# A float32 expert layer on one core: first table split 768 / 1280, selection moved forward, masked sums in column tiles

## The chip, the cores and the metric

The kernel runs on one core of a Trainium2 chip, as one program. The metric is device time in microseconds (us) of one execution. The engines are TensorE (PE), VectorE (DVE), ScalarE (ACT), GpSimd (POOL) and SyncE (SP). SP issues the plain DMAs and POOL the indirect ones that gather rows. Each engine runs its own instructions in order and waits on semaphores.

## The reference

256 tokens of width 2048 pass through two attention blocks (retention, then latent attention), a third block with two kinds of attention, and an expert layer (PEER). All is float32. The change touches only the expert layer:

```python
q = (xt @ w_query).reshape(T, 8, 2, 128)
scores = einsum('thpc,hpnc->thpn', q, sub_keys)      # 128 keys per half
vals, idx = top_k(scores, 16)
cand = vals[..., 0, :, None] + vals[..., 1, None, :]  # 16 x 16 per head
top_vals, top_c = top_k(cand, 16)                     # 128 experts per token
experts = i1 * 128 + i2;  gates = softmax(top_vals)
hdn = gelu(einsum('ted,td->te', expert_down[experts], x))
y = einsum('te,ted->td', gates * hdn, expert_up[experts])
```

Each of the two expert tables has 16384 rows (128 x 128) of 2048 floats. Each token uses 128 rows of each.

## The kernel before

**Two halves of a table.** A row of the first table (`down`) is cut at column `D1` = 896, one of the second (`up`) at `D2` = 1024. The columns before the cut are worked densely: PE multiplies every expert by every token (or every expert's coefficients by its row), and the parts that were not chosen are masked away. The columns behind the cut (`G1C` = 1152 and `G2C` = 1024) are gathered, 128 experts' rows (one per token of a tile) with each indirect DMA. There are two tiles of 128 tokens and 128 choices, so 256 such row sets per table; "row n" below is row set n.

**Query projection and selection.** PE works the query weights in 32 units, 8 for each of 4 groups of 512 columns (`PQW + 8 * g + u`, L2553 on). A unit is 24 matmuls: weights are split into two float32r parts, ACT makes the first (L729), DVE the second (`step`, L1244), up to four units ahead. `sel_scores(t, g)` (L2540 on) multiplies the queries of group g and tile t by the keys and ACT copies the result (`sel_copy`, L1077). DVE then selects: `top16` finds 16 values and their indices in 5 instructions, `select(t)` runs it over the 16 key halves and the 8 heads of a tile in two portions f of 4 heads, and writes the expert numbers (`chosen`, L1875) and the gate inputs (`gate_in`, L1880). It is a generator of 147 steps a tile. In units 17 to 31, 8 steps follow each odd unit; 9 more follow at once, so that the first portion (73 steps) is done. The remaining 221 steps are dealt out in the row loop, 5 before each row.

**First table, dense.** For each of 128 blocks SP loads `down_blocks[b]` (448 KB) into one of 4 buffers `sbuf[0]`, and PE multiplies it in 7 chunks of 128 columns by the 256 tokens (L2582). Every two blocks ACT stores the result in a table in SBUF (`DH1`, `DH`, L1119 and L1122). At pair 32 ACT first copies half of it (L1115) to where the early row buffers were; it waits for row 55 there.

**First table, gathered.** POOL issues 256 indirect DMAs (L714). Each waits for its buffer: rows 0 to 55 use 7 buffers (`abuf`), rows 56 to 255 use 4 (`bbuf`), which lie where the selection's scratch was, so row 56 (`EARLY`) waits for the whole selection (`gate_in`). The first waits for the query copy and for `chosen`. DVE multiplies each row set by the token's activations and sums (`tensor_tensor_reduce`, L1954), in program order.

**Picking.** When PE's dense results are all stored, the ones chosen are picked out, 4 tokens at a time, 32 groups q a tile: PE spreads the choices (`spread_`, L2595), ACT makes a mask (L1131, L1133), PE picks (`pick_rows`, L2613 and L2617), ACT copies (L1139), DVE multiplies by the other mask (`pick`, L1922), and PE adds over partitions into one PSUM bank (`add_picked`, L2627) with a column of ones in a window of zeros (`WINDOW`). The order on DVE is written out by hand: group q of the 64 comes right after row `PICK_AT[q]`, so from row 139 on. `hidden(t)` adds the picked and the gathered sums. From row 190 on (`HOT_AT`) DVE also makes the masks (L1944) with which PE builds (L2657) the coefficient table of tile 0 for the second table.

**Second table.** After row 255 come `hidden(1)`, `coefficients(1)` and the build of tile 1, beside the first rows of the second table; then 128 blocks of 512 KB against the coefficients on PE (L2708), beside 256 row sets on DVE (L1973).

Of the kernel before, what the change touches and what calls it, by code (L numbers as in the profile page):

```python
# [10 lines left out]
U32 = mybir.dt.uint32  # L11
# [5 lines left out]
D1, D2 = 896, 1024  # L17
# [3 lines left out]
RINGS = ((0, 7), (56, 4), (256, 6), (320, 7))  # L21
# [103 lines left out]
def build(nc, A, out):  # L125
    ctx = ExitStack()
    with ctx:
# [126 lines left out]
        XNT, HNG = at(144 * KB, 8, 256), at(144 * KB + 1792, 2, G1C)  # L254
# [31 lines left out]
        abuf = [at(HLS + G1C * i, G1C) for i in range(7)]  # L286
# [349 lines left out]
        PICK_AT = [139 + 7 * q // 5 for q in range(32)] + [185 + 2 * q for q in range(32)]  # L636
        HOT_AT = [190 + 2 * q for q in range(29)] + [248, 250, 251]


        def sync(sp):  # L640
# [16 lines left out]
            for b in range(256):  # L657
# [8 lines left out]
                if b == 130:  # L666
                    sp.wait_ge(*picked.at((1, 31)))
# [52 lines left out]
        def scalar(s):  # L720
# [16 lines left out]
            def turn(x, p, scale, bias, dst):  # L737
                T = TC_[p % 2] if x == "C" else flat(XNT[:, 2 * p:2 * p + 2, :]) if x == "E" and p < 4 else TT[p % 2]
# [341 lines left out]
            for g in range(4):  # L1080
                for u in range(8):
                    cast(PQW + 8 * g + u + 4)
                    if g == 2 and u == 1:
                        sel_copy(0, 0)
                        sel_copy(0, 1)
                for p in range(2):
                    s.wait_ge(*(used_up if p else first_bank).at(PQW + 8 * g + 7))
                    c = 4 * g + 2 * p
                    s.copy(flat(QT[:, c:c + 2, :]), bank[2 * (g % 2) + p]).then_inc(*query_copied.to((g, p)))
            for t in range(2):  # L1090
                for g in range(4):
                    if (t, g) not in ((0, 0), (0, 1)):
                        sel_copy(t, g)
# [135 lines left out]
        def vector(v):  # L1229
# [72 lines left out]
            def turn(x, p, scale, bias, dst):  # L1302
                T = TC_[p % 2] if x == "C" else flat(XNT[:, 2 * p:2 * p + 2, :]) if x == "E" and p < 4 else TT[p % 2]
# [528 lines left out]
            def select(t):  # L1832
                for f in range(2):
                    for hp in range(8 * f, 8 * f + 8):
                        if hp % 4 == 0:
                            v.wait_ge(*sel_copied.at((t, hp // 4)))
                        yield from top16(SC[t][:, hp * 128:(hp + 1) * 128], VAL[:, hp, :], IDX[:, hp, :].bitcast(U32), WK[:, 0:128])
                        v.wait_ge(*steps.at())
                    a = slice(8 * f, 8 * f + 8)
                    V2 = VAL[:, a, :].rearrange("p (h a) k -> p h a k", a=2)  # L1840
                    I2 = IDF[:, a, :].rearrange("p (h a) k -> p h a k", a=2)
                    v.tensor_copy(IDF[:, a, :], IDX[:, a, :].bitcast(U32)).then_inc(*steps.to())
# [6 lines left out]
                    for h in range(4 * f, 4 * f + 4):
                        v.wait_ge(*steps.at())  # L1850
                        yield from top16(CA[:, h % 4, :], TV[:, h, :], TC[:, h * 16:(h + 1) * 16].bitcast(U32), WK)
                    s6 = slice(64 * f, 64 * f + 64)
# [5 lines left out]
                    E4 = EQ.rearrange("p (h k) i -> p h k i", h=4)
                    for p in range(2):
                        v.wait_ge(*steps.at())  # L1860
                        v.tensor_copy(IF[p][:, s6], II[p][:, s6].bitcast(U32)).then_inc(*steps.to())
                        yield
                        v.wait_ge(*steps.at())
                        v.tensor_tensor(EQ, IF[p][:, s6].unsqueeze(2).broadcast_to([128, 64, 16]),
                                        IOTA.unsqueeze(1).broadcast_to([128, 64, 16]), ALU.is_equal).then_inc(*steps.to())
                        yield
                        v.wait_ge(*steps.at())
                        v.tensor_tensor(E4, E4, I2[:, :, p, :].unsqueeze(2).broadcast_to([128, 4, 16, 16]),
# [901 lines left out]
```

## Time and profile before

| | us |
|---|---|
| median of 3 runs | 2964.51 (2962.3 to 2968.74) |
| the profiled execution, device time | 2959.61 |
| its span, first to last instruction | 2957.8 |
| PE busy | 2832.6 (96%) |
| DVE busy | 2064.4 (70%) |
| ACT busy | 1118.0 (38%) |
| POOL busy | 553.0 (19%) |

The page is of one execution. Busy time is the time in which at least one instruction of the engine runs; matmuls overlap, so a single one's duration is longer than its share of the time. A row of a timeline gives start, time, engine, line, operation, output and inputs with shapes, how many are merged, and in brackets how long the engine was idle before and what ended that. In the table by stretches PEclk is the granted clock of TensorE as a share of 2.4 GHz, and DMA the mean busy share of the 16 DMA engines. The expert layer begins near 1698 us.

### The profile page before, as it was taken

To read this page: it belongs to the slowest core of one execution; us is meant where nothing else is said; L and a number is where in the kernel's file an instruction comes from. 1 tells how busy PE (TensorE), PEld (TensorE's weight loads), DVE (VectorE), ACT (ScalarE), POOL (GpSimd) and SP (SyncE) were. 2 spreads that over 40 slices of the span, in tenths; PEclk is the share of its full clock that TensorE was granted. 3 is DMA by queue.
4 is the path that set the end of the run, shared out by engine and by line. 5 is a ranking of instruction groups with operands and counts; after the bars stand their busy time and mean duration, and the time that the engine had idled before them with its cause. 6 is when DMAs were issued, how large, how long until landed. Compare 5 with 4: busy or idle time off the path is not lost.

```text
span 2957.8 us, 41368 instructions
## 1 busy us (share of the span) xinstructions
PE 2832.6 (96%) x16385; PEld 2343.4 (79%) x16385; DVE 2064.4 (70%) x3109; ACT 1118.0 (38%) x1741; POOL 553.0 (19%) x534
## 2 busy tenths in 40 slices
PE   5799999999999999899999999999999989999997
PEld 4699999997879988798887799888898978444443
DVE  5778777778775456744656668985668999566666
ACT  3344444445454445644455541112036986000000
POOL 1000000000000000000000002234345458545443
PEclk9999999999999999999999999999999999999999
DMA  9987787877866634365443546999988888999997
GB/s 385 351 267 265 265 266 265 266 264 260 299 207 179 175 111 167 125 203 175 138 127 119 192 155 235 319 340 404 406 325 285 294 304 313 405 410 409 409 410 320
DMA packets 345761, 799.60 MB, mean 270 GB/s; under 512 B 40105, under 2 KB 95649, under 8 KB 344801
## 3 DMA queue, kind: packets, MB, share of 16 engines
q1 hardware_dynamic: 270576, 505.70, 50.0%
q0 software_dynamic: 74992, 291.27, 26.4%
q8 instruction: 130, 2.13, 0.3%
q14 instruction: 63, 0.51, 0.1%
HBM read 794.76 MB, written 2.10 MB: 269 GB/s over the span
## 4 chain that ended last, share of the span: by engine, by line
PE 65%; DMA 16%; DVE 6%; ACT 5%; POOL 4%; issue 4%; SPq 0%; DVEq 0%; ACTq 0%; POOLq 0%
PE ps L2020 16%; PE ps L2022 15%; PE ps L2021 15%; PE ps L2582 13%; DMA s<-in_up_rows,s 12%; POOL s L714 4%; DMA s<-in_down_rows,s 2%; DMA s<-in_ada_first 2%; DVE s L1973 1%; ACT s L1161 1%; DVE r L1244 1%; DVE s L1954 1%; DMA s<-in_ret_first 1%; ACT r L729 1%; PE ps L2314 1%
## 5 line engine op out<-in xcount | busy, mean ns | idle before, releaser
L2020 PE MATMUL ps<-r,r 128*128 128x256 f32 (+1 forms) x3232 | 1042.4, 323 | 9.8 <-DVE r L1244 7.5
L2022 PE MATMUL ps<-r,r 128*128 128x256 f32 (+1 forms) x3232 | 1023.8, 317 | 0.0
L2021 PE MATMUL ps<-r,r 128*128 128x256 f32 (+1 forms) x3232 | 1023.3, 317 | 0.0
L1244 DVE TENSOR_TENSOR r<-s,r 128x1024 fp32r<-128x1024 f32 (+2 forms) x532 | 640.2, 1212 | 425.5 <-ACT r L729 424.4
L729 ACT CAST r<-s 128x1024 fp32r<-128x1024 f32 (+2 forms) x532 | 548.9, 1039 | 765.8 <-PE ps L2022 706.1
L2020 PEld LDWEIGHTS ps<-r,r 128*128 128x128 f32 x3232 | 617.3, 191 | 66.0 <-issue 19.8
L2021 PEld LDWEIGHTS ps<-r,r 128*128 128x128 f32 x3232 | 617.5, 191 | 42.6 <-issue 5.3
L2022 PEld LDWEIGHTS ps<-r,r 128*128 128x128 f32 x3232 | 616.9, 191 | 39.8
L2708 PE MATMUL ps<-s,big 128*128 128x512 f32 x1024 | 442.5, 595 | 1.3 <-DMA s<-in_up_blocks 1.3
L1973 DVE SCALAR_TENSOR_TENSOR s<-s,s,s 128x1024 f32<-128x1024 f32 x256 | 328.6, 1284 | 163.8 <-DMA s<-in_up_rows,s 162.3
L1954 DVE CUSTOM_DVE_ANT_0 s<-s,s 128x1152 f32<-128x1152 f32 x256 | 345.5, 1353 | 107.6 <-DMA s<-in_down_rows,s 107.2
L2708 PEld LDWEIGHTS ps<-s,big 128*128 128x128 f32 x1024 | 195.6, 191 | 247.6 <-issue 244.6
L2582 PE MATMUL ps<-s,s 128*128 128x256 f32 x1792 | 387.2, 379 | 0.0
L2582 PEld LDWEIGHTS ps<-s,s 128*128 128x128 f32 x1792 | 341.0, 190 | 45.5
L714 POOL DMA_INDIRECT s<-in_down_rows,s x256 | 265.1, 1035 | 526.1 <-DVE s L1954 337.5
L714 POOL DMA_INDIRECT s<-in_up_rows,s x256 | 277.8, 1085 | 229.3 <-DVE s L1973 200.1
L696 POOL DMA_DIRECT2D s<-in_final_norm_g x1 | 0.5, 540 | 1053.0 <-DVE s L1376 1053.0
L1282 DVE SCALAR_TENSOR_TENSOR s<-s,s,s 128x512 f32<-128x512 f32 x240 | 179.7, 749 | 4.5
L1206 ACT ACTIVATE s<-s 128x512 f32<-128x512 f32 x4 | 2.5, 630 | 446.6 <-DVE s L1973 446.6
L1119 ACT COPY big<-ps 128x512 f32<-128x512 f32 x32 | 19.6, 611 | 171.5 <-PE ps L2582 171.5
L1122 ACT COPY big<-ps 128x512 f32<-128x512 f32 x32 | 19.3, 607 | 160.7 <-PE ps L2582 160.7
L2627 PE MATMUL ps<-s,s 128*128 128x128 f32 x512 | 71.5, 283 | 2.7 <-DVE s L1922 1.9
(314 smaller groups left out, 2328.0 us busy)
## 6 DMA issues: line engine op xcount, KB each, us to landing
s<-in_ada_w SPq DMA_DIRECT2D x128, 512.0 KB, 5.3
s<-in_up_blocks SPq DMA_DIRECT2D x128, 512.0 KB, 6.8
s<-in_ret_w_in SPq DMA_DIRECT2D x112, 512.0 KB, 5.4
s<-in_down_blocks SPq DMA_DIRECT2D x128, 448.0 KB, 6.5
s<-in_w_in SPq DMA_DIRECT2D x96, 512.0 KB, 3.9
s<-in_ada_first SPq DMA_DIRECT2D x64, 512.0 KB, 7.9
s<-in_ret_w_out SPq DMA_DIRECT2D x64, 512.0 KB, 5.7
s<-in_ret_w_in SPq DMA_DIRECT2D x112, 256.0 KB, 3.9
```

Source lines behind the costliest of these rows:

```text
L714: g.indirect_dma_start(out=row_buf(n), out_offset=None, in_=down_rows if n < 256 else up_rows, in_offset=bass.IndirectOffsetOnAxis(ap=EI[t ...
L729: s.copy(hi_of(w), raw_of(w)).then_inc(*hi_made.to(w))
L1244: v.tensor_tensor(lo_of(w), raw_of(w), hi_of(w).bitcast(F), ALU.subtract).then_inc(*lo_made.to(w))
L1282: r = v.scalar_tensor_tensor(out=acc, in0=w, scalar=cact[:, k:k + 1], in1=acc, op0=ALU.mult, op1=ALU.add)
L1954: v.tensor_tensor_reduce(row_buf(n), row_buf(n), HNG[:, t, :], 1.0, 0.0, ALU.mult, ALU.add, HD[t][:, j:j + 1]).then_inc(*rows_used.to(n))
L1973: v.scalar_tensor_tensor(out=X[:, t, D2:], in0=row_buf(256 + n), scalar=HD[t][:, j:j + 1], in1=X[:, t, D2:], op0=ALU.mult, op1=ALU.add).th ...
L2020: pe.matmul(o, lh, rh, start=start, stop=False, skip_group_check=True)
L2021: pe.matmul(o, lh, rl, start=False, stop=False, skip_group_check=True)
L2022: return pe.matmul(o, ll, rh, start=False, stop=stop, skip_group_check=True)
L2582: r = pe.matmul(bank[4 + q % 4][:, j * 256:(j + 1) * 256], w[:, k, :], XNT[:, k, :], start=k == 0, stop=k == D1 // 128 - 1)
L2627: r = pe.matmul(SUMS, WINDOW[:, 127 - n:255 - n], PR[(32 * t + q) % 3][:, k * 128:(k + 1) * 128], start=n == 0, stop=n == 127, skip_group_ ...
L2708: r = pe.matmul(bank[2 * t + b][:, 0:H2C], CO[t][:, i2, :], sbuf[1][i2 % NS][:, b * H2C:(b + 1) * H2C], start=i2 == 0, stop=i2 == 127)
```

## The change

- `D1` goes from 896 to 768: a block of the first table has 6 chunks (384 KB), a gathered row 1280 columns. Early row buffers are 6, for rows 0 to 53. The host's arrays are cut accordingly.
- Selection: PE issues the scores of group g - 1 for both tiles after units 1 and 3 of group g, and only those of the last group after the projection. DVE takes 4 steps after each unit from the eleventh on. The order of the portions is now first portion of both tiles, then second portion of both; each has 74 steps, as the gate subtraction is halved. 4 steps are dealt out before each row.
- Masked sums: the four matmuls of a group have 32 weight columns each and write 32 partitions each of the bank; the tokens of group q are q, 32 + q, 64 + q and 96 + q instead of 4q to 4q + 3.
- Picks, comparisons and `hidden(0)` are at other row numbers; the picks of tile 0 start after row 131.
- Some tiles lie elsewhere in SBUF, and SP waits for the last pick at block 129 instead of 130.

```diff
-D1, D2 = 896, 1024
+D1, D2 = 768, 1024
-RINGS = ((0, 7), (56, 4), (256, 6), (320, 7))
+RINGS = ((0, 6), (54, 4), (256, 6), (320, 7))
...
-        WINDOW = at(144 * KB + 1536, 255)
+        WINDOW = at(kept_end + 512, 63)
+
+        def token(q, k):
+
+            return 32 * k + q
...
-        quads = [(t, g) for t in range(2) for g in range(4)]
+        quads = [(t, g) for g in range(4) for t in range(2)]
...
-        chosen = sig("chosen", [(t, f) for t in range(2) for f in range(2)])
+        chosen = sig("chosen", [(t, f) for f in range(2) for t in range(2)])
...
-        PICK_AT = [139 + 7 * q // 5 for q in range(32)] + [185 + 2 * q for q in range(32)]
-        HOT_AT = [190 + 2 * q for q in range(29)] + [248, 250, 251]
+        PICK_AT = [131 + 8 * q // 5 for q in range(32)] + [184 + 2 * q for q in range(32)]
+        HOT_AT = [189 + 2 * q for q in range(29)] + [247, 249, 251]
...
-                if b == 130:
+                if b == 129:
                     sp.wait_ge(*picked.at((1, 31)))
...
-                    if g == 2 and u == 1:
-                        sel_copy(0, 0)
-                        sel_copy(0, 1)
+                    if g and u in (1, 3):
+                        sel_copy(u // 2, g - 1)
...
             for t in range(2):
-                for g in range(4):
-                    if (t, g) not in ((0, 0), (0, 1)):
-                        sel_copy(t, g)
+                sel_copy(t, 3)
...
-                if q in (20, 40):
-                    picks(q // 20 - 1)
+                if q in (24, 40):
+                    picks(q // 40)
...
-                v.tensor_tensor(GT[t], TV, TV[:, :, 0:1].broadcast_to([128, 8, 16]), ALU.subtract).then_inc(*gate_in.to(t))
+                hs = slice(4 * f, 4 * f + 4)
+                r = v.tensor_tensor(GT[t][:, hs, :], TV[:, hs, :], TV[:, hs, 0:1].broadcast_to([128, 4, 16]), ALU.subtract)
+                if f:
+                    r.then_inc(*gate_in.to(t))
...
             def both():
-                for t in range(2):
-                    yield from select(t)
+                for f in range(2):
+                    for t in range(2):
+                        yield from select(t, f)
...
-            left = 73
             for g in range(4):
                 for u in range(8):
                     step(PQW + 8 * g + u)
-                    if g >= 2 and u % 2:
-                        for _ in range(8):
-                            if left:
-                                next(choice)
-                                left -= 1
-            while left:
-                next(choice)
-                left -= 1
+                    if 8 * g + u >= 10:
+                        for _ in range(4):
+                            next(choice)
...
                 if n:
-                    for _ in range(5):
+                    for _ in range(4):
                         next(choice, None)
...
+                if n == 184:
+                    hidden(0)
                 if n == 186:
-                    hidden(0)
-                if n == 188:
                     coefficients(0)
...
-                    if g == 2 and u == 1:
-                        sel_scores(0, 0)
-                        sel_scores(0, 1)
+                    if g and u in (1, 3):
+                        sel_scores(u // 2, g - 1)
...
-                    n = 4 * q + k
-                    r = pe.matmul(SUMS, WINDOW[:, 127 - n:255 - n], PR[(32 * t + q) % 3][:, k * 128:(k + 1) * 128],
-                                  start=n == 0, stop=n == 127, skip_group_check=True)
+                    r = pe.matmul(SUMS[32 * k:32 * k + 32, :], WINDOW[:, 31 - q:63 - q], PR[(32 * t + q) % 3][:, k * 128:(k + 1) * 128],
+                                  start=q == 0, stop=q == 31, skip_group_check=True)
```

## Rows read from the trace of the kernel before

**Rows 1.** The chain that ended last, by line, on the page (part 4).

```profile
PE ps L2020 16%; PE ps L2022 15%; PE ps L2021 15%; PE ps L2582 13%; DMA s<-in_up_rows,s 12%; POOL s L714 4%; DMA s<-in_down_rows,s 2%; DMA s<-in_ada_first 2%; DVE s L1973 1%; ACT s L1161 1%; DVE r L1244 1%; DVE s L1954 1%; DMA s<-in_ret_first 1%; ACT r L729 1%; PE ps L2314 1%
```

**Rows 2.** Stretches: us, busy (x) of PE, PEld, DVE, ACT, POOL; PEclk, DMA, GB/s.

```profile
1755.00:1796.00 41.00, 41.00 (x344) 41.00 (x343) 34.52 (x106) 13.00 (x16) 0.00 (x0) 1.00 0.19 66
1800.00:1960.00 160.00, 160.00 (x746) 141.19 (x745) 147.42 (x414) 19.14 (x34) 52.07 (x50) 1.00 0.93 334
1960.00:2090.00 130.00, 130.00 (x605) 114.66 (x604) 84.26 (x125) 20.66 (x28) 53.61 (x53) 1.00 1.00 389
2187.00:2300.00 113.00, 103.39 (x873) 100.22 (x872) 92.73 (x143) 72.80 (x119) 62.72 (x51) 0.98 0.82 272
2300.00:2430.00 130.00, 119.03 (x989) 115.41 (x988) 122.79 (x191) 117.33 (x268) 62.05 (x64) 0.98 0.87 294
2425.00:2440.00 15.00, 8.98 (x45) 7.63 (x46) 12.19 (x17) 7.14 (x14) 11.18 (x10) 0.68 0.91 321
2495.00:2942.00 447.00, 445.71 (x1041) 198.81 (x1039) 283.57 (x223) 2.15 (x6) 221.13 (x216) 0.99 1.01 402
```

**Rows 3.** Timeline of DVE (start, us): rows 0, 45, 54, 139, 140, 185, 255.

```profile
1812.55 1.36 DVE L1954 CUSTOM_DVE_ANT_0 s<-s,s 128x1152 f32<-128x1152 f32 x1 [6.63 <-DMA s<-in_down_rows,s]
...
1969.60 1.35 DVE L1954 CUSTOM_DVE_ANT_0 s<-s,s 128x1152 f32<-128x1152 f32 x1
...
1983.74 1.36 DVE L1954 CUSTOM_DVE_ANT_0 s<-s,s 128x1152 f32<-128x1152 f32 x1 [0.94 <-DMA s<-in_down_rows,s]
...
2182.15 1.36 DVE L1954 CUSTOM_DVE_ANT_0 s<-s,s 128x1152 f32<-128x1152 f32 x1 [1.04 <-DMA s<-in_down_rows,s]
...
2193.28 1.35 DVE L1954 CUSTOM_DVE_ANT_0 s<-s,s 128x1152 f32<-128x1152 f32 x1
...
2285.58 1.36 DVE L1954 CUSTOM_DVE_ANT_0 s<-s,s 128x1152 f32<-128x1152 f32 x1
...
2428.52 1.36 DVE L1954 CUSTOM_DVE_ANT_0 s<-s,s 128x1152 f32<-128x1152 f32 x1 [1.24 <-DMA s<-in_down_rows,s]
```

**Rows 4.** Groups by line from 1500 us on (count, busy us, mean ns).

```profile
L2582 PE MATMUL ps<-s,s 128*128 128x256 f32 x1792 | 387.2, 379 | 0.0
L1244 DVE TENSOR_TENSOR r<-s,r 128x1024 fp32r<-128x1024 f32 x80 | 96.4, 1223 | 59.8 <-ACT r L729 59.7
```

**Rows 5.** Timeline of DVE, ACT and PE, 2340 to 2348 us.

```profile
2340.87 0.75 DVE L1922 SCALAR_TENSOR_TENSOR s<-ps,s,s 128x512 f32<-128x512 f32 x1
2344.91 0.75 DVE L1922 SCALAR_TENSOR_TENSOR s<-ps,s,s 128x512 f32<-128x512 f32 x1
...
2344.31 0.57 ACT L1139 COPY s<-ps 128x512 f32<-128x512 f32 x1
...
2346.75 1.11 PE L2627 MATMUL ps<-s,s 128*128 128x128 f32 x8
```

**Rows 6.** Timeline of ACT and POOL at the start of the gather.

```profile
1795.08 0.58 ACT L1089 COPY s<-ps 128x512 f32<-128x512 f32 x1 [0.85 <-PE ps L2022]
...
1806.79 1.01 POOL L714 DMA_INDIRECT s<-in_down_rows,s  x1 [174.71 <-DVE s L1875]
```

**Rows 7.** DMA issues, median us to landing: 1960:2090, 2187:2286, 2286:2430.

```profile
s<-in_down_rows,s POOLq DMA_INDIRECT x53, 7.6
...
s<-in_down_rows,s POOLq DMA_INDIRECT x45, 6.0
...
s<-in_down_rows,s POOLq DMA_INDIRECT x68, 5.6
```

**Rows 8.** Timeline of POOL, 2196 to 2203 us.

```profile
2196.84 0.94 POOL L714 DMA_INDIRECT s<-in_down_rows,s  x1 [1.00 <-DVE s L1954]
2200.90 1.63 POOL L714 DMA_INDIRECT s<-in_down_rows,s  x1 [0.30 <-issue]
```

**Rows 9.** Timeline of PE, 62 to 64 us.

```profile
63.08 0.64 PE L2060 MATMUL ps<-s,s 128*32 128x256 f32 x8
63.65 0.39 PE L2020 MATMUL ps<-r,r 128*128 128x256 f32 x1
```

More of the change, by code:

```diff
@@ L284, in build @@
         assert kept_end <= LBO + 4 * 384, kept_end - LBO
-        abuf = [at(HLS + G1C * i, G1C) for i in range(7)]
+        abuf = [at(HLS + G1C * i, G1C) for i in range(6)]
         bbuf = [at(W + G1C * i, G1C) for i in range(4)]
@@ L1830, in top16, with select @@
                 yield
[L1832 to L1842, printed above, removed]
+            def select(t, f):
+                for hp in range(8 * f, 8 * f + 8):
+                    if hp % 4 == 0:
+                        v.wait_ge(*sel_copied.at((t, hp // 4)))
+                    yield from top16(SC[t][:, hp * 128:(hp + 1) * 128], VAL[:, hp, :], IDX[:, hp, :].bitcast(U32), WK[:, 0:128])
+                    v.wait_ge(*steps.at())
+                a = slice(8 * f, 8 * f + 8)
+                V2 = VAL[:, a, :].rearrange("p (h a) k -> p h a k", a=2)
+                I2 = IDF[:, a, :].rearrange("p (h a) k -> p h a k", a=2)
+                v.tensor_copy(IDF[:, a, :], IDX[:, a, :].bitcast(U32)).then_inc(*steps.to())
+                yield
+                v.wait_ge(*steps.at())
+                v.tensor_tensor(CA.rearrange("p h (i j) -> p h i j", i=16),
+                                V2[:, :, 0, :].unsqueeze(3).broadcast_to([128, 4, 16, 16]),
+                                V2[:, :, 1, :].unsqueeze(2).broadcast_to([128, 4, 16, 16]), ALU.add).then_inc(*steps.to())
+                yield
+                for h in range(4 * f, 4 * f + 4):
+                    v.wait_ge(*steps.at())
+                    yield from top16(CA[:, h % 4, :], TV[:, h, :], TC[:, h * 16:(h + 1) * 16].bitcast(U32), WK)
+                s6 = slice(64 * f, 64 * f + 64)
+                v.wait_ge(*steps.at())
+                v.tensor_scalar(II[0][:, s6].bitcast(U32), TC[:, s6].bitcast(U32), 4, None, ALU.logical_shift_right)
+                yield
+                v.tensor_scalar(II[1][:, s6].bitcast(U32), TC[:, s6].bitcast(U32), 15, None, ALU.bitwise_and).then_inc(*steps.to())
+                yield
+                E4 = EQ.rearrange("p (h k) i -> p h k i", h=4)
+                for p in range(2):
+                    v.wait_ge(*steps.at())
+                    v.tensor_copy(IF[p][:, s6], II[p][:, s6].bitcast(U32)).then_inc(*steps.to())
@@ L1848, in select @@
                     yield
[L1849 to L1852, printed above, removed]
                     v.wait_ge(*steps.at())
-                    v.tensor_scalar(II[0][:, s6].bitcast(U32), TC[:, s6].bitcast(U32), 4, None, ALU.logical_shift_right)
+                    v.tensor_tensor(E4, E4, I2[:, :, p, :].unsqueeze(2).broadcast_to([128, 4, 16, 16]),
+                                    ALU.mult).then_inc(*steps.to())
@@ L1855, in select @@
                     yield
-                    v.tensor_scalar(II[1][:, s6].bitcast(U32), TC[:, s6].bitcast(U32), 15, None, ALU.bitwise_and).then_inc(*steps.to())
+                    v.wait_ge(*steps.at())
+                    v.tensor_reduce(EF[t][:, p, s6], EQ, AX.X, ALU.add).then_inc(*steps.to())
                     yield
[L1858 to L1868, printed above, removed]
-                                        ALU.mult).then_inc(*steps.to())
-                        yield
-                        v.wait_ge(*steps.at())
-                        v.tensor_reduce(EF[t][:, p, s6], EQ, AX.X, ALU.add).then_inc(*steps.to())
-                        yield
@@ L1918, in pick @@
                     v.wait_ge(*steps.at())
-                    v.memset(WINDOW[:, 127:128], 1.0).then_inc(*steps.to())
+                    v.memset(WINDOW[:, 31:32], 1.0).then_inc(*steps.to())
                     v.wait_ge(*steps.at())
@@ L2561, in tensor @@
             for t in range(2):
-                for g in range(4):
-                    if (t, g) not in ((0, 0), (0, 1)):
-                        sel_scores(t, g)
+                sel_scores(t, 3)
             def turn_picks(t):
```

39 lines of the change are left out of this document (19 added, 20 removed).

## The prediction

> **What bounds the kernel now.** I began with the chain that ended last [rows 1]. It is mostly TensorE (PE): L2020 to L2022 are the projections ahead of the expert layer, L2582 the dense half of the first expert table (13% of the span), the DMA for `in_up_rows` the second table. By that view the dense half is the path, and it is what the change cuts. The table by stretches [rows 2] says more. In 1960 to 2090 PE is busy 130.00 of 130 us, but DMA is also at 1.00 (389 GB/s). In 1800 to 1960 VectorE (DVE) is at 147.42 of 160. In 2187 to 2430 PE, DVE and, at the end, ScalarE (ACT) are all near full while DMA falls to 0.82 and 0.87. In 2495 to 2942 PE (445.71 of 447) and DMA (1.01) are full together. So two streams run side by side and the stage ends with the slower: PE's blocks, and the 256 gathered rows, each issued by POOL, landed by DMA and multiplied by DVE in program order. Picks stand in DVE's queue behind fixed row numbers, and `hidden(1)` stands behind row 255. I therefore followed row times [rows 3]: row 0 starts at 1812.55, row 45 at 1969.60, row 54 at 1983.74, row 139 at 2182.15, row 140, behind the first pick, at 2193.28, row 185 at 2285.58, row 255 at 2428.52. Nothing of the second table's heavy part can start before row 255 is done, and no instruction behind it changes. The question is when row 255 starts.
>
> **The change, part by part.**
>
> *Dense half.* 6 instead of 7 chunks: 1536 of 1792 matmul instructions remain. 387.2 us [rows 4] times 6/7 is 331.9, so PE gives back 55.3 us. This is cover, not path, unless the rows keep up.
>
> *Row width.* A row grows from 576 to 640 KB. On DVE a product of 1152 columns takes 1.36 us [rows 3]; a pick of 512 takes 0.75 [rows 5], so 128 columns more cost 0.12 by that slope, 0.15 in proportion; I take 0.13, thus 1.49.
>
> *Start of the gather.* Before, POOL waited for the selection (L1875) and issued at 1806.79, though the queries were copied at 1795.66 [rows 6]. Now the first half of the first tile's selection is done within the projection, and the query copy decides. Four score groups move ahead of it (6 instead of 2; PE pays them either way). A group is four 128-column matmuls, 8 instructions; the 8 of L2627 take 1.11 us with their end, by estimate 0.9 without [rows 5]. The copy ended at 1795.66 and now ends at 1799.2, and 0.3 later for the wider gain products on DVE. With 0.9 to the issue and 5.76 from there to row 0, as before, row 0 is at 1806.2: 6.4 us earlier. The cover for the moved selection is DVE's room in the projection: PE runs 344 matmuls in 41.00 us without a pause while DVE is busy 34.52 [rows 2], so a unit of 24 lasts 2.88 us; 22 units and four score groups are 67 us, and 22 splits at 1.22 [rows 4] with 88 steps at 0.44 (96/221, below) need 66. Selection of the second four heads cannot start before the scores of the second query group are copied, two units after DVE asks, but the splits run four units ahead. I take 0; if the cover fails, PE waits for splits and all slips by up to 5 us. PE's last score groups now alternate with ACT's copies, 1.6 us more, paid by PE's slack.
>
> *Rows 0 to 53.* Row 0 to row 45 took 157.05 us: 45 products at 1.36 are 61, leaving 96 for 221 selection steps. Now 208 remain, 14 cheap ones fewer and one subtraction more: 91. With 52 products at 1.49 (77.5) the last step falls at 1806.2 + 168.5 = 1974.7. Bounds 3 us either side. DMA demand then is 207 GB/s of rows and 152 of blocks, below the 389 it has shown. POOL holds row 54 until that last step, with only row 53 in flight; before, the last ten early rows covered this. Landing takes 6.0 to 7.6 us [rows 7], so row 54 starts near 1981 with a gap of some 3.5 us, against 1983.74. ACT's copy of the first half-table at the 32nd pair waits for row 53; if late it delays PE, which has slack.
>
> *Rows 54 to 112.* Before: (2182.15 − 1983.74) / 85 = 2.334 us a row with DMA full [rows 2, 3]. The blocks still take 384 KB in 2.59 us, the same rate as 448 in 3.02, so the rows keep their share and the pitch goes with the bytes: 2.334 × 10/9 = 2.594. Bounds: 2.40 if part of the pitch is not bytes, 2.65. PE starts at 1802 and is through at 2134; the last block lands some 3 us earlier. By 2131 the rows are at 54 + 150/2.594 = 112. Here PE's gain is lost: picks stand behind row 131.
>
> *Rows 112 to 131.* DMA is free of blocks; four buffers go round. A round is product, POOL's pause of 0.30 [rows 8], landing, and 0.16 us for the added 64 KB at 402 GB/s: 1.49 + 0.30 + 6.0 + 0.16 = 8.0, 2.0 us a row. Bounds 1.49 (DVE alone) to 2.1. 19 rows: 38 us, row 131 at 2169. PE idles some 35 us. The stall of DVE at the first pick goes, since ready results wait: rows 139 and 140 start 11.13 us apart [rows 3], 9 more than a product and a pick take.
>
> *Rows 131 to 183, picks of tile 0.* Before, 45 rows in 92.30 us, 2.051 each, with DVE waiting for rows; the round grows by 0.13 + 0.16, a quarter of it per row: 2.124, 110.4 us. Bounds: 1.96 (DVE: 8 products and 5 picks at 0.75) and 2.30 (every issue at the slow 1.63 instead of 0.94 [rows 8], 0.69/4 more). Add 0.5 for the window's memset and 1.5 for a half clock after the idle time: where PE is busy 8.98 of 15 us its mean granted clock is 0.68, so part of it at 1.2 instead of 2.4 GHz [rows 2]. Row 183 at 2281.4.
>
> *Rows 183 to 255.* Before 142.94 us for 70 rows. A pair of rows with one pick and one comparison repeats every 4.04 us [rows 5], and the pick at 2344.91 starts 0.03 after ACT's copy ends (2344.88): DVE waits for ACT, and two products, comparison and pick fill what is left but for some 0.2. Two wider products add 0.26 to DVE, of which that slack takes most: 4.10. Bounds 4.04 and 4.30. 32 × 0.06 = 1.9, two rows more at 2.04 are 4.1: 149.0. Row 255 at 2430.4, against 2428.5.
>
> *Masked sums in column tiles.* Same 8 instructions per group, weights 32 wide. The only such form in the trace, L2060, puts 8 of 256 columns into 0.57 us to the next matmul [rows 9], against 0.86 to 1.11 for L2627's 8 of 128. Half the columns and the same loads: 0.3 to 0.6, a saving of 0.3 to 0.5 us a group. PE is busy 119.03 of 130 there, so it loses its share of the limit, but ACT and DVE still set 4.04 and more: worth 0. The Trainium skill ("TensorEngine Tiling (Array Packing)", Key Properties) says that changing the tiling mode drains the engine; the row shows a drain well below the gain, so by the trace nothing changes. By the rule at its worst it is the last rival below.
>
> *Second table.* SP waits for the last pick one block earlier; one block is loaded ahead instead of two, and dense work starts 65 us later. Nothing.
>
> **Sum.** Row 0 is 6.4 us earlier, row 54 2.7, row 131 at 2169. From there row 140 would start at 2169 + 9 × 2.124 = 2188.1, 5.2 before its old 2193.28, the stall of 9 us being the reason. 43 rows at 0.073 more give back 3.1, memset and clock 2.0, the last part 2.0: row 255 is 1.9 us later. All behind it keeps its length, so the profiled execution's own 2959.61 (span 2957.8, start and end around it 1.8) would be 2961.5. The median of the runs is 2964.51, 4.9 above that execution; added to it the sum gives 2966.4, and as the bounds reach further down than up I take 2965, no change.
>
> **Rivals.**
> 1. *The chain is right and PE's 55 us come out*: 2909. For it: PE is on the chain all through 1800 to 2187. Against: DMA at 1.00 moves 8.4 MB more in sum, 16.8 of rows less 8.4 of blocks. Chance 0.04.
> 2. *The round of four buffers is shorter once blocks are gone*, and rows go at 1.75 and then at DVE's 1.96: 19 × 0.25 + 52 × 0.164 = 13 us less, 2952. For it: landing was 5.6 in 2286 to 2430 [rows 7], and picks are thinner. Against: that landing was with 294 GB/s. Chance 0.19.
> 3. *The round grows (other side)*: four buffers, larger rows, rows alone on DMA (0.87 busy at only 294 GB/s, so 320 is near 0.95) and products that slow POOL's issue to 1.63. 0.7 to 1.0 us a round is 12 to 18 us over 71 rows; from row 183 it decides only once landing passes 8.2 − 1.49 − 0.30 = 6.4 us, another 2 to 7. About 2980. The Trainium skill ("SBUF — State Buffer", "SBUF: two separate sides") has the lock of the pair shared by VectorE and GpSimd hold up descriptor writing; the issues of 1.63 us agree. Chance 0.14.
> 4. *The tiled sums cost PE time*: 0.5 us a group (0.39 lost on the way in and out, 0.3 saved) on 32 groups where PE is near its limit: 16 us, 2980. Against: rows 9. Chance 0.05.
>
> The forecast holds 0.58; its own range, from the bounds above, is 2957 to 2974, of which 0.04 lies more than 0.2% below and 0.08 more than 0.2% above. 0.2%, 5.9 us, is about what a measurement here tells from no change. Faster: 0.04 + 0.19 + 0.04 = 0.27; slower: 0.14 + 0.05 + 0.08 = 0.27; same 0.46. For 8 in 10 the range takes most of rival 2 and the near part of 3 and 4: 2951 to 2979.
>
> **What would show it.** L2582 near 332 us and ending near 2134; row 131 near 2169 with PE idle before the first pick; 2.6 us a row before, 2.0 to 2.1 behind; 4.10 us a pair; row 255 within 8 us of 2430. It is wrong if DVE does not wait for rows there, if splits hold PE up in the projection, or if landing passes 6.4 us after row 183.

## The result, and the profile after

The change is slower by a quarter of a per cent. 20 runs of it have a median of 2973.53 us (2969.91 to 2981.3), 20 of the kernel before beside them 2965.93 us; the ratio is 1.0027 [1.0020, 1.0034], some 8 us. The profiled execution takes 2970.06 us (span 2968.3) against 2959.61.

The chain of waits of the changed kernel, by engine and by line (part 4 of the page):

```profile
PE 52%; DMA 22%; DVE 16%; POOL 4%; issue 3%; ACT 2%; SPq 0%; DVEq 0%; ACTq 0%; POOLq 0%
PE ps L2019 16%; PE ps L2021 15%; PE ps L2020 15%; DMA s<-in_up_rows,s 12%; DMA s<-in_down_rows,s 8%; DVE s L1953 7%; POOL s L719 4%; DMA s<-in_ada_first 2%; DVE s L1972 2%; DVE r L1246 1%; PE ps L2313 1%; ACT r L734 1%; DVE s L1943 1%; PE ps L2449 0%; DMA s<-in_ret_first 0%
```

Beside [rows 1], the dense half (L2582 there, L2578 now) has left the chain, and the gathered rows stand in its place: their DMA with 8% and their product (L1953) with 7% of the span. Its groups of instructions (count, busy us, mean ns, idle before) say that the work itself shrank and grew as intended:

```profile
L1953 DVE CUSTOM_DVE_ANT_0 s<-s,s 128x1280 f32<-128x1280 f32 x256 | 379.8, 1486 | 104.5 <-DMA s<-in_down_rows,s 103.2
L2578 PE MATMUL ps<-s,s 128*128 128x256 f32 x1536 | 333.3, 379 | 1.8 <-DMA s<-in_down_blocks 1.7
```

PE gave up 387.2 − 333.3 = 53.9 us [rows 4]. The stretches (us, then busy of PE, PEld, DVE, ACT, POOL, then PEclk, DMA, GB/s) show that it bought idle time, and that the gathered rows still had DMA full (410 GB/s) up to 2132:

```profile
2090.00:2132.00 42.00, 42.00 (x197) 36.96 (x196) 25.74 (x37) 4.95 (x8) 15.07 (x16) 1.00 1.03 410
2132.00:2174.00 42.00, 14.23 (x80) 12.81 (x78) 29.05 (x41) 7.46 (x12) 27.52 (x19) 0.71 0.91 323
2200.00:2285.00 85.00, 72.86 (x570) 62.50 (x568) 72.04 (x101) 44.92 (x70) 50.29 (x39) 0.78 0.87 300
2505.00:2952.00 447.00, 444.84 (x1039) 197.83 (x1038) 283.75 (x222) 1.69 (x5) 219.44 (x217) 0.99 1.01 402
```

Between 2132 and 2174 PE works 14 of 42 us, since DVE still has rows ahead of the first pick. The timeline of PE in the changed kernel (start, us) has the last two score groups, a wait near the start of the dense half, its end, the wait for DVE, and the new sums:

```profile
1800.88 1.13 PE L2544 MATMUL ps<-s,s 128*128 128x128 f32 x8 [0.72 <-issue]
1802.68 1.16 PE L2544 MATMUL ps<-s,s 128*128 128x128 f32 x8 [0.68 <-ACT s L1082]
...
1810.08 2.18 PE L2578 MATMUL ps<-s,s 128*128 128x256 f32 x9 [1.05 <-DMA s<-in_down_blocks]
...
2133.70 5.13 PE L2578 MATMUL ps<-s,s 128*128 128x256 f32 x23
...
2174.39 1.12 PE L2613 MATMUL ps<-r 128*128 128x128 f32 x4 [26.33 <-DVE s L1921]
...
2347.56 0.43 PE L2622 MATMUL ps<-s,s 128*32 128x128 f32 x8
```

The timeline of DVE in the changed kernel answers to [rows 3]; these are rows 0, 54, 111, 131, the first pick, rows 139, 140, 183, two rows that lie one pair of rows apart, and row 255:

```profile
1805.64 1.49 DVE L1953 CUSTOM_DVE_ANT_0 s<-s,s 128x1280 f32<-128x1280 f32 x1 [2.83 <-DMA s<-in_down_rows,s]
...
1980.48 1.49 DVE L1953 CUSTOM_DVE_ANT_0 s<-s,s 128x1280 f32<-128x1280 f32 x1 [3.75 <-DMA s<-in_down_rows,s]
...
2127.66 1.49 DVE L1953 CUSTOM_DVE_ANT_0 s<-s,s 128x1280 f32<-128x1280 f32 x1 [0.97 <-DMA s<-in_down_rows,s]
...
2171.85 1.49 DVE L1953 CUSTOM_DVE_ANT_0 s<-s,s 128x1280 f32<-128x1280 f32 x1
...
2173.59 0.75 DVE L1921 SCALAR_TENSOR_TENSOR s<-ps,s,s 128x512 f32<-128x512 f32 x1
...
2189.20 1.49 DVE L1953 CUSTOM_DVE_ANT_0 s<-s,s 128x1280 f32<-128x1280 f32 x1
...
2191.28 1.48 DVE L1953 CUSTOM_DVE_ANT_0 s<-s,s 128x1280 f32<-128x1280 f32 x1
...
2285.50 1.49 DVE L1953 CUSTOM_DVE_ANT_0 s<-s,s 128x1280 f32<-128x1280 f32 x1
...
2340.05 1.48 DVE L1953 CUSTOM_DVE_ANT_0 s<-s,s 128x1280 f32<-128x1280 f32 x1
...
2344.13 1.48 DVE L1953 CUSTOM_DVE_ANT_0 s<-s,s 128x1280 f32<-128x1280 f32 x1
...
2436.74 1.49 DVE L1953 CUSTOM_DVE_ANT_0 s<-s,s 128x1280 f32<-128x1280 f32 x1 [0.99 <-DMA s<-in_down_rows,s]
```

Between profiled executions the part ahead of the expert layer differs by up to 5 us. For comparisons I therefore count from the start of DVE's product that makes the gains of the gathered columns (`HNG`): 1708.5 before, 1709.9 after. All columns below are read from the timeline of DVE; "end" is the end of the span.

| us from the gain product | before | after | e1 | e3 | e4 | e5 | e11 | e7 | e8 |
|---|---|---|---|---|---|---|---|---|---|
| row 0 | 104.0 | 95.8 | 95.9 | 96.1 | 95.9 | 95.6 | 96.1 | 95.9 | 95.7 |
| row 54 | 275.2 | 270.6 | 259.3 | 259.8 | 271.2 | 259.3 | 259.3 | 263.3 | 263.9 |
| row 111 | 408.7 | 417.8 | 392.8 | 397.7 | 418.0 | 391.9 | 396.1 | 410.1 | 398.8 |
| row 131 | 455.6 | 462.0 | 441.8 | 444.4 | 475.6 | 439.4 | 442.9 | 455.3 | 444.9 |
| row 139 | 473.6 | 479.3 | 461.4 | 462.5 | 492.3 | 458.1 | 461.5 | 472.7 | 461.3 |
| row 140 | 484.7 | 481.4 | 487.6 | 487.8 | 494.6 | 460.4 | 463.8 | 474.7 | 463.5 |
| row 183 | 573.9 | 575.6 | 575.5 | 577.6 | 590.2 | 563.6 | 572.4 | 565.9 | 551.8 |
| row 255 | 720.0 | 726.9 | 725.0 | 728.5 | 744.9 | 710.4 | 719.2 | 720.4 | 701.0 |
| end | 1249.3 | 1258.4 | 1256.1 | 1258.7 | 1279.5 | 1240.0 | 1249.1 | 1253.4 | 1232.4 |

The account of after against before, stretch by stretch: 8.2 us gained to row 0, 3.6 lost to row 54, 13.7 lost to row 111 (wider rows on a full DMA), 2.7 gained to row 131, 9.7 gained to row 140 (9.0 of it at the first pick, whose stall is gone), 5.0 lost to row 183, 5.2 to row 255, 2.3 behind it. The sum is +9.2 (9.1 by the table, from rounding).

Each column is one execution, and its end differs from that of before by another amount than the medians of all runs do: 9.1 us against 7.6 for the change, but 30.2 against 21.9 for e4, 6.8 against 1.5 for e1, and 4.1 against −1.2 for e7. Six kernels with rows of 1152 columns that do the same up to row 139, but for one PSUM bank (e1, e3, e5, e11, and e10 and e12 further down), reach row 111 at 391.9 to 397.7. Differences of a few us in the table are therefore hints, and the medians decide on what an edit costs.

### The profile page after: what moved, and what is told of

Read it like the earlier page. It is cut to its first block, busy times and chain, and to the rows that moved or that the text cites. A ratio compares the mean times of both kernels' runs of the same rounds, so it can differ in the third digit from the quotient of the medians.

```text
span 2968.3 us, 40855 instructions
## 1 busy us (share of the span) xinstructions
PE 2785.9 (94%) x16129; PEld 2272.4 (77%) x16129; DVE 2094.9 (71%) x3111; ACT 1121.6 (38%) x1741; POOL 564.2 (19%) x534
## 4 chain that ended last, share of the span: by engine, by line
PE 52%; DMA 22%; DVE 16%; POOL 4%; issue 3%; ACT 2%; SPq 0%; DVEq 0%; ACTq 0%; POOLq 0%
PE ps L2019 16%; PE ps L2021 15%; PE ps L2020 15%; DMA s<-in_up_rows,s 12%; DMA s<-in_down_rows,s 8%; DVE s L1953 7%; POOL s L719 4%; DMA s<-in_ada_first 2%; DVE s L1972 2%; DVE r L1246 1%; PE ps L2313 1%; ACT r L734 1%; DVE s L1943 1%; PE ps L2449 0%; DMA s<-in_ret_first 0%
## 5 line engine op out<-in xcount | busy, mean ns | idle before, releaser
L1953 DVE CUSTOM_DVE_ANT_0 s<-s,s 128x1280 f32<-128x1280 f32 x256 | 379.8, 1486 | 104.5 <-DMA s<-in_down_rows,s 103.2
L719 POOL DMA_INDIRECT s<-in_down_rows,s x256 | 279.5, 1092 | 519.2 <-DVE s L1953 318.1
L2578 PE MATMUL ps<-s,s 128*128 128x256 f32 x1536 | 333.3, 379 | 1.8 <-DMA s<-in_down_blocks 1.7
L2578 PEld LDWEIGHTS ps<-s,s 128*128 128x128 f32 x1536 | 290.5, 190 | 44.0 <-issue 4.0
L2613 PE MATMUL ps<-r 128*128 128x128 f32 x256 | 48.3, 318 | 47.0 <-DVE s L1921 46.8
L2609 PE MATMUL ps<-s,big 128*128 128x128 f32 x512 | 82.2, 311 | 1.1 <-ACT s L1135 1.1
L2613 PEld LDWEIGHTS ps<-r 128*128 128x128 f32 x256 | 40.5, 225 | 49.4 <-DVE s L1921 49.4
```

The source lines that it names most:

```text
L719: g.indirect_dma_start(out=row_buf(n), out_offset=None, in_=down_rows if n < 256 else up_rows, in_offset=bass.IndirectOffsetOnAxis(ap=EI[t ...
L1953: v.tensor_tensor_reduce(row_buf(n), row_buf(n), HNG[:, t, :], 1.0, 0.0, ALU.mult, ALU.add, HD[t][:, j:j + 1]).then_inc(*rows_used.to(n))
L2578: r = pe.matmul(bank[4 + q % 4][:, j * 256:(j + 1) * 256], w[:, k, :], XNT[:, k, :], start=k == 0, stop=k == D1 // 128 - 1)
L2613: r = pe.matmul(bank[b1][:, k * 128:(k + 1) * 128], IDR[:, token(q, k):token(q, k) + 1].broadcast_to([128, 128]), EFR[t][:, 0, :], start=T ...
```

## The experiments

My first theory was that the wider rows cost all of the 8 us: more bytes while DMA is full, longer products where DVE paces. The rivals were that the tiled sums or the moved selection cost something, that the picks stand at the wrong rows, and that TensorE's clock, 0.78 in 2200 to 2285 where [rows 2] have 0.98, makes the picks slow.

**One edit at a time, at the old cut.** e1 is the kernel before with the earlier selection alone, e2 with the tiled sums alone, e3 the changed kernel with the cut back at 896 and the picks back behind row 139.

```
e1, e3:  D1, D2 = 896, 1024;  RINGS = ((0, 7), (56, 4), ...)
         PICK_AT = [139 + 7 * q // 5 for q in range(32)] + [185 + 2 * q ...]
e2:     -pe.matmul(SUMS, WINDOW[:, 127 - n:255 - n], ...)
        +pe.matmul(SUMS[32 * k:32 * k + 32, :], WINDOW[:, 31 - q:63 - q], ...)
```

> Before, with the earlier selection alone (896 columns dense, rows of 1152, sums untiled, picks from row 139). Theory (row stream decides; the earlier gather is worth about 6.6 us at row 0): row 0 near 1806, row 54 some 5 us earlier, but the picks still wait for PE's dense half, which ends at 2188 as before, so DVE's stall at the first pick grows from 9 to about 14 us and row 255 moves by 0 to -2 us: ratio 0.999 to 1.001. Rival (the start of the gather is on the path): all 6 us arrive at the end, ratio 0.998.

> Before, with the masked sums in four column tiles alone. Theory: PE's time for a group falls from 0.96 to about 0.6 us; a pair of rows after row 185 stays at 4.04 us as ACT sets it, and tile 0's picks, which follow each other on PE every 2.7 us, lose at most 0.3 us each, so row 255 moves by 0 to -5 us: ratio 0.998 to 1.000. Rival (changing the tiling mode costs more than it saves): pairs at 4.3 to 4.5 us, 8 to 15 us slower, ratio 1.003 to 1.005.

> The changed kernel with the first table cut at 896 again (7 chunks, rows of 1152, 7 early buffers, row numbers of before): earlier selection and tiled sums. Theory (the wider rows are what costs): ratio 0.997 to 1.000, 8 to 16 us below the changed kernel; pair at 4.04. Rival (one of the two other edits costs the 8 us): ratio near 1.003 here too.

Measured: e1 1.0006 [0.9997, 1.0015], e2 1.0002 [0.9992, 1.0011], e3 1.0020 [1.0011, 1.0028]. So each edit alone changes nothing that could be told, and the two together, with the cut untouched, lose nearly as much as the whole change; my expectation for e3, 0.997 to 1.000, was wrong. The timeline of DVE in e1 shows where the earlier gather goes; these are row 139 and the first pick with what precedes it:

```profile
2174.16 1.36 DVE L1953 CUSTOM_DVE_ANT_0 s<-s,s 128x1152 f32<-128x1152 f32 x1 [1.12 <-DMA s<-in_down_rows,s]
...
2195.37 0.27 DVE L1916 MEMSET s<- 128x255 f32 x1 [19.85 <-ACT big L1124]
2199.71 0.75 DVE L1921 SCALAR_TENSOR_TENSOR s<-ps,s,s 128x512 f32<-128x512 f32 x1 [3.94 <-ACT s L1141]
```

The rows come to row 139 12 us earlier (table: 461.4 against 473.6), and DVE then stands still until PE's dense results are stored (L1124) and the first pick has gone round: row 140 is 2.9 us later than before. That is the lateness of PE's dense half, which ends 481.8 us after the gain product, against 478.9 before: it starts 1.8 us later and takes 1.1 us more. The gain of the rows was turned into a longer wait, because the pick's place in the row order did not move. With 7 chunks PE is the later of the two streams here, with 6 the rows are. Why e3 is 0.14% slower than e1, whose row 140 comes at the same time, stays open.

**Picks earlier.** If DVE keeps PE waiting for 26 us in the changed kernel, why not pick sooner? e4: `PICK_AT = [113 + 20 * q // 9 for q in range(32)] + ...`.

> The changed kernel with tile 0's picks behind rows 113 to 181 instead of 131 to 180, where PE's dense half ends. Theory (rows set the pace by the round of four buffers, the pick's row number only lets PE idle): PE's pause of 26 us at 2148 goes, the half clock with it, row 131 is no later than 2174 (a pick adds 0.67 us to a row that has over 0.5 to spare), row 183 comes 1 to 4 us earlier, the end 1 to 4 us earlier than the changed kernel: ratio 1.001 to 1.0025. Rival (the picks stand too late and that is the loss): 8 us or more come back, ratio 1.000 or less. Second rival (picks between rows delay POOL's issues): slower than the changed kernel, 1.003 or more.

1.0072 [1.0060, 1.0084], the worst of all. The timeline of DVE in e4, around the first pick:

```profile
2135.08 1.49 DVE L1953 CUSTOM_DVE_ANT_0 s<-s,s 128x1280 f32<-128x1280 f32 x1 [1.02 <-DMA s<-in_down_rows,s]
...
2144.80 0.11 DVE L1916 MEMSET s<- 128x63 f32 x1 [8.22 <-ACT big L1124]
...
2149.17 0.75 DVE L1921 SCALAR_TENSOR_TENSOR s<-ps,s,s 128x512 f32<-128x512 f32 x1 [4.13 <-ACT s L1141]
```

DVE loses some 12 us here, and with four row buffers the gather stops with it; row 131 is 13.6 us later than in the changed kernel, and the median 13.3 us higher (2986.82 against 2973.53). I had expected 1 to 4 us less. PE's idle time cost nothing; DVE's does. That sends the positions the other way.

**Picks later.** e5 is e3 with `PICK_AT = [149 + 17 * q // 16 ...]`. e11 is e5 with the sums not tiled, so e1 with the later picks. Later picks at the cut of 768 were not run.

> The 896-column version with earlier selection and tiled sums, tile 0's picks behind rows 149 to 181 instead of 139 to 182. In the version with row 139 DVE stood 25 us before row 140, because rows are 12 us ahead and PE's dense half ends 3 us late. Theory (the stall wastes the rows' lead): rows 140 to 149 run during the wait, 32 picks then follow each other at PE's 2.3 to 2.7 us, 74 to 86 us from the end of the dense half; row 185 comes 2 to 12 us earlier than in the version with row 139: ratio to before 0.997 to 1.001. Rival (it is not the stall but the time per row behind it): no gain, 1.002.

> 896 columns, earlier selection, picks from row 149, but masked sums untiled. In the tiled version PE paces tile 0's picks at 2.28 us a group. Theory: untiled it is 2.68, so 32 groups take 13 us more and row 185 is 8 to 13 us later than there: ratio to before 0.998 to 1.001. Rival (tiling is worth nothing, as it was when done alone): 0.996 here too.

e5: 2952.76 us, 0.9958 [0.9944, 0.9972], faster than both kernels and more than I had expected. e11: 1.0000 [0.9991, 1.0008]. In the timeline of DVE of e5 DVE waits 0.80 and 5.41 us for the first pick instead of e1's 19.85 and 3.94:

```profile
2191.33 0.11 DVE L1916 MEMSET s<- 128x63 f32 x1 [0.80 <-ACT big L1124]
...
2196.97 0.75 DVE L1921 SCALAR_TENSOR_TENSOR s<-ps,s,s 128x512 f32<-128x512 f32 x1 [5.41 <-ACT s L1141]
```

The rows 140 to 149 run in what was the stall. Then 32 picks fall in 33 rows and PE paces them, and now the tiling matters. What DVE waited for in e5 between 2190 and 2275 (us in total, times, longest):

```profile
DVE s L1921 <- ACT s L1141: 14.8, 26, 5.4
DVE s L1953 <- DMA s<-in_down_rows,s: 0.9, 2, 0.7
```

It waits for the picks (ACT copies what PE picked) and hardly for rows. The timelines of PE, a group apart, in e5:

```profile
2229.92 1.11 PE L2609 MATMUL ps<-s,big 128*128 128x128 f32 x8
...
2231.35 0.43 PE L2622 MATMUL ps<-s,s 128*32 128x128 f32 x8
...
2232.20 1.11 PE L2609 MATMUL ps<-s,big 128*128 128x128 f32 x8
```

and in e11, where L2623 is the sum that is not tiled:

```profile
2205.44 1.10 PE L2609 MATMUL ps<-s,big 128*128 128x128 f32 x8
...
2206.78 1.10 PE L2623 MATMUL ps<-s,s 128*128 128x128 f32 x8
...
2208.12 1.10 PE L2609 MATMUL ps<-s,big 128*128 128x128 f32 x8
```

2.28 us a group against 2.68: 0.40 us, times 32 groups 12.8 at most. Over all 32 groups the picks on DVE stand 2.38 us apart in e5 and 2.69 in e11. Row 183 is 8.8 us earlier (563.6 against 572.4), the end 9.1, the medians' ratios differ by 0.42%, 12 us. The tiled sums are worth nothing in the kernel before (e2) and 9 to 12 us where PE paces.

**The clock.** e6 is the changed kernel with 240 matmuls of 256 columns put between the dense half and the first pick, so that PE does not stand idle; e9 is the changed kernel with untiled sums, which keeps PE busier in the pick stretch.

```
e6:  pe.wait_ge(*picks_rounded.at(0))
     for n in range(240):
         pe.matmul(bank[7][:, 0:256], IDR, flat(EFR[0]), start=True, stop=True)
e9:  pe.matmul(SUMS, WINDOW[:, 127 - n:255 - n], ...)    # D1 = 768
```

> The changed kernel with 240 extra matmuls of 256 columns (29 us, results unused) between the dense half and the first pick, so that TensorE does not idle. Theory (the half clock after the pause slows tile 0's picks): granted clock in 2132 to 2200 near 1.0, row 183 comes 1 to 4 us earlier, ratio to before 1.0015 to 1.0025 instead of 1.0027. Rival (the clock is not on the path, the rows are): no change at row 183, 1.0027.

> The changed kernel with the masked sums 128 columns wide as before. PE does 0.5 us more per group. Theory A (the rows set the pace, PE has room): within 0.05% of the changed kernel, 1.0025 to 1.003. Theory B (less PE work lets the clock fall to half, which then delays the picks): granted clock higher in 2180 to 2430 and the end 2 to 4 us earlier, 1.0015 to 1.002. Rival (the tiling is worth its 0.5 us a group, 16 us over tile 1): 1.005 or more.

1.0035 [1.0022, 1.0049] and 1.0044 [1.0029, 1.0059], neither faster than the change's 1.0027 [1.0020, 1.0034]. The stretches of e6 (columns as above):

```profile
2130.00:2200.00 70.00, 64.70 (x498) 59.66 (x496) 50.33 (x72) 19.74 (x32) 42.47 (x31) 0.93 0.87 305
2200.00:2290.00 90.00, 74.61 (x597) 64.09 (x594) 75.72 (x105) 46.84 (x74) 52.29 (x42) 0.80 0.88 299
```

and of e9:

```profile
2200.00:2290.00 90.00, 76.11 (x584) 73.95 (x583) 76.97 (x107) 45.44 (x71) 51.73 (x42) 0.91 0.90 302
2290.00:2430.00 140.00, 131.79 (x1049) 126.35 (x1049) 135.26 (x199) 125.40 (x281) 65.25 (x67) 0.98 0.92 315
```

e6 lifts the clock ahead of row 140 (0.93 in 2130 to 2200, where the changed kernel has 0.78) but not behind it; e9 holds 0.91 and 0.98 in the stretches where the changed kernel has 0.79 and 0.94, and gains nothing, though it also gives PE more work. So neither settles it alone. The waits of the changed kernel between 2174 and 2286, all of DVE's and the longest of PE's (us in total, times, longest), do:

```profile
DVE s L1953 <- DMA s<-in_down_rows,s: 16.6, 19, 2.1
PE ps L2613 <- DVE s L1921: 40.9, 9, 26.3
```

DVE, which sets the pace, waits only for rows there and never for a pick, and PE waits for DVE. The theory of the clock falls.

**The width, in two parts.** e7 is the changed kernel whose product takes only 1152 of the 1280 gathered columns (DVE's part of the width; the last 128 are left out of the sum). e8 gathers only 1152 of them (both parts; columns 768 to 895 are left out); PE's 6 chunks stay.

```
e7:  v.tensor_tensor_reduce(row_buf(n)[:, 0:1152], row_buf(n)[:, 0:1152], HNG[:, t, 0:1152], 1.0, ...)
e8: -G1C, G2C = D - D1, D - D2
    +G1C, G2C = 1152, D - D2
```

> The changed kernel with the row product over 1152 of the 1280 gathered columns; the last 128 are left out of the sum. DMA is unchanged. Theory: a product takes 0.13 us less; rows 0 to 53, bound by DVE, gain 7 us, but rows 54 to 112 are bound by DMA and the gap at row 54 absorbs it in part; behind row 183 the pair returns to 4.04: 2 to 3 us. Ratio to before 1.000 to 1.0015. Rival (DMA and the round of four buffers set everything behind row 54): within 0.05% of 1.0027.

> The changed kernel, dense half still 6 chunks, but rows and products of 1152 columns (896 on), so that columns 768 to 895 of the first table are left out. Theory (the row stream is the path, and its width is what the change pays): against the changed kernel rows 0 to 53 gain 6 us, rows 54 to 131 go at 2.33 instead of 2.55 while blocks run and a little faster after, 10 to 14 us, the pair behind row 183 returns to 4.04, 3 us: 18 to 25 us faster than the changed kernel, ratio to before 0.994 to 0.997. Rival (the pick's place behind row 131 or the sums cost the time): within 5 us of the changed kernel, 1.001 to 1.003.

e7: 0.9991 [0.9981, 1.0002]; e8: 0.9936 [0.9924, 0.9948]. Against the changed kernel that is 0.36% (11 us) and 0.91% (27 us). So the width costs some 27 us, of which the product is 5 (by the traces' ends) to 11 (by the medians) and the bytes the rest; the other parts of the change, PE's shorter dense half among them, would without it be worth about 19 us. I had expected e7 at 1.000 to 1.0015 and e8 at 0.994 to 0.997, so both parts of the width are dearer than I thought. In the table e8 gains 6.7 us to row 54, 12.3 more to row 111, and 8 more behind row 140. It is the fastest kernel of all with a granted clock of 0.74 in 2200 to 2285.

```profile
2200.00:2285.00 85.00, 73.24 (x547) 61.95 (x547) 69.63 (x108) 46.27 (x81) 51.80 (x40) 0.74 0.87 285
```

**A smaller wait.** The last score group waits 0.68 us for ACT's copy of a PSUM bank (PE, 1802.68 above). e10 is e5 with that group in bank 4, e12 the same with `PICK_AT = [151 + q ...]`.

```
 def sel_scores(t, g):
+    b = 4 if (t, g) == (1, 3) else 4 + g
```

> The fastest version so far (896 columns, earlier selection, tiled sums, picks from row 149), with the scores of tile 1's last group in the free PSUM bank 4 instead of behind ACT's copy of tile 0's. Theory (PE's dense half is the path between 1803 and 2190 there): it starts 0.9 to 1.5 us earlier, and so does everything behind: ratio to before 0.9950 to 0.9957. Rival (rows are the path there): no change, 0.9958.

> The same with the picks behind rows 151 to 182, one to a row. Theory: rows 150 and 151 run in the 5.4 us in which DVE waits for the first pick, and PE still paces at 2.28 us a group, so row 183 comes 1 to 3 us earlier: 0.994 to 0.9955. Rival (the first pick simply starts later): 1 to 3 us slower than with row 149.

0.9965 [0.9953, 0.9978] and 0.9958 [0.9945, 0.9971]: as e5, and not the gain that I expected of either. The timeline of PE in e10 says why:

```profile
1805.49 2.02 PE L2545 MATMUL ps<-s,s 128*128 128x128 f32 x16 [0.72 <-issue]
1808.19 4.15 PE L2579 MATMUL ps<-s,s 128*128 128x256 f32 x18 [0.68 <-ACT s L1082]
```

The two score groups now run as one, and the dense half, which takes the next bank, waits the same 0.68 us. From the first score group to the dense half it is 2.70 us, against 2.80.

## Why the prediction was right or wrong

Most of the mechanisms held, the round of four buffers was put too small, and the call did not hold. "No change" was taken as likeliest with 2965. The time lies within the stated 2951 to 2979, but the ratio's whole interval lies at 0.20 to 0.34% slower, at the edge of that case and beyond it; slower by more than 0.2% had been given 0.27. By steps:

- *Dense half*: 333.3 us for 331.9, and off the chain, as said. It ended near 2138.8, not 2134: it started at 1803.7 instead of 1802 (two score groups with a wait for a copy between them), and loads of blocks held it for 1.7 us in all.
- *Row 0*: 1805.64 for 1806.2, with the query copy deciding, as said. The agreement to half a us is luck: the timeline of POOL has the first issue 0.65 us later than the 1800.4 of the sum, and from there to row 0 it took 4.59 us, not 5.76. The selection within the projection held nothing up: PE waits 2.6 us for DVE's splits between 1712 and 1804, against 2.3 in the kernel before.

```profile
1801.05 1.01 POOL L719 DMA_INDIRECT s<-in_down_rows,s  x1 [167.71 <-ACT s L1093]
```

- *Rows 0 to 54*: 1980.48 for 1981, with the gap of 3.75 us for 3.5.
- *Rows 54 to 112*: (2127.66 − 1980.48) / 57 = 2.58 us a row for 2.594. The largest loss, and the best founded term: pitch by bytes. e8 shows it: 134.9 us from row 54 to row 111 against 147.2, while e7, which narrows only the product, has 146.8.
- *Rows 112 to 131*: row 131 at 2171.85 for 2169, 2.9 us late. Row 112 is where it was said to be; the 19 behind it took 2.19 us each, not 2.0, above the upper bound of 2.1 (2.31 in e6, 2.24 in e9). The timeline of POOL in the changed kernel shows a part of the round that I had at its short value; the line of DVE is the product beside its first issue:

```profile
2148.59 2.14 POOL L719 DMA_INDIRECT s<-in_down_rows,s  x1 [1.68 <-DVE s L1953]
2151.03 1.24 POOL L719 DMA_INDIRECT s<-in_down_rows,s  x1 [0.30 <-issue]
2152.58 1.57 POOL L719 DMA_INDIRECT s<-in_down_rows,s  x1 [0.30 <-issue]
2154.45 1.96 POOL L719 DMA_INDIRECT s<-in_down_rows,s  x1 [0.30 <-issue]
2156.72 0.94 POOL L719 DMA_INDIRECT s<-in_down_rows,s  x1 [0.30 <-issue]
...
2148.43 1.49 DVE L1953 CUSTOM_DVE_ANT_0 s<-s,s 128x1280 f32<-128x1280 f32 x1
```

  The 15 issues between 2139 and 2172 take 0.94 to 2.17 us, 1.44 in the mean, and mostly stand one right behind the other. The 10 that took over 1 us all start while a product of DVE runs, and end 0.81 us after it does (here the product ends at 2149.92, the issue at 2150.73); the other 5 start while none runs and take 0.94. This is what the third rival named, at a fraction of its price. By estimate, the mean issue of 1.44 instead of 0.94 adds 0.50 us to a round, of the 0.76 by which a round (4 × 2.19) is longer than the 8.0 of the sum. The landing times of the gathers, which could be the rest, are not in this trace. That the long issues make the pitch is read from these rows and was not tested by itself.
- *First pick*: rows 139 and 140 are 2.08 us apart instead of 11.13 [rows 3]. The stall is gone, as said, and PE idled 26.33 us in one piece for an expected 35. The price of PE's gain is right: nothing.
- *Rows 131 to 183*: 113.65 us for 112.4. I had given the half clock 1.5 us of it; DVE waited for rows alone there, so no such price shows, and the rows went at 2.19 us each instead of 2.124.
- *Rows 183 to 255*: 151.24 us for 149.0, 2.2 too few. The steady pair was right (4.08 us, 2340.05 to 2344.13, and 4.12 in the mean of 22 pairs, for 4.10), though its reason changed: DVE, which had waited for ACT, is now busy 134.85 of 140 us in 2290 to 2430. Most of the miss is in the transition, rows 183 to 200, where tile 1's picks set in: 37.7 us against 34.9 before, which I had taken as unchanged. But this is hardly beyond what single executions differ in: the six kernels named under the table, with narrow rows and tile 1's picks where they were before, have 34.9 to 36.9 there.
- *Tiled sums*: 0.43 us with their end for 1.11 [rows 5], no sign of a drain that eats the gain. The Trainium skill ("TensorEngine Tiling (Array Packing)", Key Properties) has the engine drain at a change of mode; a group's pitch of 2.28 against 2.68 us shows that what it costs here is less than what is saved. "Worth 0" is right for the kernel before (e2 1.0002). In the changed one e9 leaves it open: without the tiling the ratio is 1.0044 against 1.0027, 5 us, with intervals that overlap. Where PE paces, e5 and e11 show 9 to 12 us.
- *Second table*: nothing was said to change; the stretch from row 255 to the end took 531.6 us for 529.3. The other kernels have 529.5 (e2) to 534.6 (e4) for it, with no edit there. What makes this spread stays open.
- *Sum*: 2.9 + 1.2 + 2.2 on the rows and 2.3 behind them are the 8.6 us between 2961.5 and the profiled 2970.06. The step that failed is the round of four buffers, said to take 2.0 us a row and measured at 2.19: it cost 2.9 us up to row 131 and 1.2 behind it. The transition behind row 183 was short by 2.2 us, which may be spread. A further one was the last: the sum added to the median gave 2966.4, and I took 2965 because the bounds reached further down, while every stretch behind row 112 came out longer than said.
- *What no step held*: that the gain of the edits hangs on `PICK_AT`. I reckoned that the stall of 9 us would go, not where the picks would best stand. e5 is 12.5 us faster than the kernel before, with the old cut and the picks ten rows later.

## What to carry to other kernels

Where two streams meet at a place written by hand, first read which comes late (here 9 us of DVE at the first pick before, 26 us of PE after): at that place a shift of work wins at most the wait that it removes, and an earlier stream needs the meeting place moved with it. Price a shift on both sides: PE, which had slack once the rows were the later stream, was relieved of 54 us, and the rows, which had none, paid some 27 us. A saving that measures zero by itself (the tiled sums) should be measured again once something else has made its engine the pacer.

## What the runs showed of the hardware

- A granted clock of 0.71 to 0.79, where it was 0.98 to 1.00, around and after 26 us without work on PE, cost nothing that shows: in 2174 to 2286 DVE waits 16.6 us for rows and never for what PE makes.
- POOL's issue of a gather takes 0.94 us, unless it starts while DVE multiplies a row: then it ends 0.81 us after the product does. In the changed kernel this holds for all 37 issues of over 1 us between 2139 and 2430, and none of the 99 short ones starts beside a product.
- Eight matmuls of 128 columns on 32 weight columns end 0.43 us after they start, on 128 weight columns 1.10 us; among the other matmuls of a group the whole group gets 0.40 us shorter (e5 and e11).
- A lead that DVE gains ahead of a stretch in which DMA is full outlives it: e7 saves only on DVE, is 7.3 us ahead at row 54, and 7.7 at row 111, with DMA near full between them. The other kernels with rows of 1280 columns (the changed one, e4, e6, e9) reach row 111 within 1.6 us of each other.
- In the changed kernel DMA moves 410 GB/s in 2090 to 2132 and 402 in the second table.
